# Seven products for eight in the merge's last two branches, and reordered groups, tiles and dummy products around the feed-forwards

### What does this kernel compute?

```python
# first block: four branches yA..yD of width 512, merged under gates
gates = jax.nn.sigmoid(zG).reshape(bsz, seq, N_BRANCH, D_MODEL)   # zG = x @ w_in_first[gate columns]
merged = jnp.zeros((bsz, seq, D_MODEL), F32)
for n, yb in enumerate((yA, yB, yC, yD)):
    merged = merged + gates[:, :, n] * (yb @ w_branch[layer, n])
mix = merged @ w_out[layer]
x = _layernorm(DEEPNORM_ALPHA * x + mix, ln1_g[layer], ln1_b[layer], dt)
...
x = _layernorm(DEEPNORM_ALPHA * x + moe_out + ple, ln2_g[layer], ln2_b[layer], dt)

# second block: two layers, each with a feed-forward before and behind its mixer
def swiglu(x, w_in, w_out):
    g, u = jnp.split(x @ w_in, 2, axis=-1)
    return (jax.nn.silu(g) * u) @ w_out
h = h + (0.5 * swiglu(rms_norm(h, ffn1_norm[layer]), ffn1_w_in[layer], ffn1_w_out[layer])).astype(h.dtype)
...   # even_mixer in layer 0, odd_mixer in layer 1
h = h + (0.5 * swiglu(rms_norm(h, ffn2_norm[layer]), ffn2_w_in[layer], ffn2_w_out[layer])).astype(h.dtype)
```

### Which lines change?

The last two of the merge's four branches are computed in Strassen's form: eight units of two output tiles, each with a gate product set (4 tiles) and a branch product set (2 tiles), and the weight stream is ordered to fit. In the feed-forwards the last output takes its groups as 1, 2, 4, 4. ScalarE and VectorE share the scaled input tiles in another way (0, 1, 4, 5 and 2, 3, 6, 7). In the first feed-forward ScalarE in place of VectorE writes `x`, and one set of sums is made ahead of the inverse root. Twenty dummy products follow each feed-forward but the last, and six follow each output projection.

```diff
 DOWN_GROUPS = [(q, range(sum(sizes[:n]), sum(sizes[:n + 1])))
-               for q, sizes in enumerate([(4, 4, 2, 1)] * 4) for n in range(4)]
+               for q, sizes in enumerate([(4, 4, 2, 1)] * 3 + [(1, 2, 4, 4)]) for n in range(4)]
...
-    gated_pairs(pairs[EARLY_PAIRS:])
+    gated_pairs(pairs[EARLY_PAIRS:2 * DT])
+    for n in (2, 3):
+        for d in range(DT // 2):
+            per_out("w_in_first", None, kx, [g0 + n * D + d * P, g0 + n * D + (d + DT // 2) * P])
+            per_out("w_branch", (0, n), range(WT), [d * P, (d + DT // 2) * P])
...
+        units = [(n, q) for n in (2, 3) for q in range(DT // 2)]
...
         def _(pe):
-            gated.tensor(pe, rest)
-            gated.end(pe)
+            for i, (n, q) in enumerate(units):
+                yb = K.y_branch[:, n]
+                products.tensor(pe, 2 * i, 4, lambda k: x[:, k, 0:H], lambda k: x[:, few + k, 0:H], lambda k: x[:, few + k, H:T],
+                                lambda k: x_sums[:, 0, k, :], lambda k: x_sums[:, 1, k, :], lambda k: x_sums[:, 3, k, :], lambda k: x_sums[:, 2, k, :],
+                                t_ready=xt_ready if i == 0 else None)
+                products.tensor(pe, 2 * i + 1, 2, lambda k: yb[:, k, 0:H], lambda k: yb[:, 2 + k, 0:H], lambda k: yb[:, 2 + k, H:T],
+                                lambda k: y_sums[:, 0, k, :], lambda k: y_sums[:, 1, k, :], lambda k: yb[:, k, H:T], lambda k: y_fourth[:, k, :],
+                                t_ready=yt_ready if q == 0 else None)
...
         def _(act):
-            gated.scalar(act, rest)
+            for i in range(len(units)):
+                products.scalar(act, 2 * i)
+                act.wait_ge(products.free.sem, products.free.start + 2 * i + 1)
+                act.activation(gated.gate[:, :, :], products.blocks(), ACT.Sigmoid).then_inc(*gate_made.post())
+                products.scalar(act, 2 * i + 1)
...
-            gated.vector(dve, rest)
+            products.vector_sums(dve, 0, 0, 4)
+            right_sums(dve, (x[:, 0:few, :], x[:, few:DT, :]), [x_sums[:, i] for i in range(3)], H, xt_ready, t3=x_sums[:, 3])
+            for i, (n, q) in enumerate(units):
+                if q == 0:
+                    right_sums(dve, (K.y_branch[:, n, 0:2, :], K.y_branch[:, n, 2:4, :]), [y_sums[:, 0], y_sums[:, 1], y_fourth], H, yt_ready)
+                products.vector_sums(dve, 2 * i + 1, 24 * i + 16, 2)
+                products.vector(dve, 2 * i, 2 * i)
+                if i + 1 < len(units):
+                    products.vector_sums(dve, 2 * i + 2, 24 * (i + 1), 4)
+                dve.wait_ge(*gate_made.take())
+                products.vector(dve, 2 * i + 1, 2 * i + 1)
+                dve.tensor_tensor(out=gated.prod[:, :, :], in0=products.blocks(), in1=gated.gate[:, :, :], op=ALU.mult).then_inc(*product_made.post())
+                dve.wait_ge(*product_made.posted())
+                both = merged[:, q:q + few + 1:few, :]
+                dve.tensor_tensor(out=both, in0=both, in1=gated.prod[:, :, :], op=ALU.add).then_inc(*summed_up.post())
+                dve.wait_ge(*summed_up.posted())
...
+            act.wait_ge(*ln.scaled.posted())
             for j in range(DT):
-                act.wait_ge(*x_written.take())
+                act.activation(K.x[:, j, META:T2], total[:, j, :], ACT.Identity, bias=col("ln2_b", j)).then_inc(*x_written.post())
+                act.wait_ge(*x_written.posted())
                 K.rms.square(act, j)
...
+            if not last:
+                idle_products(K, 7, 20)
...
-                for j in range(few):
+                for j in (0, 1, few, few + 1):
                     act.activation(xg[:, j, :], K.x[:, j, t0:T2], ACT.Copy, scale=K.col(gain, layer * DT + j)).then_inc(*x_half.post())
...
-                for j in range(few, DT):
+                for j in (2, 3, few + 2, few + 3):
                     dve.tensor_scalar(xg[:, j, :], K.x[:, j, t0:T2], K.col(gain, layer * DT + j), None, ALU.mult).then_inc(*rms.hn_ready.post())
...
                 products.vector(dve, 2 * q, 2 * q)
                 if first is not None and q == 0:
+                    products.vector_sums(dve, 2, 32, 4)
                     rms.inverse_root(dve)
...
         stream_linear(K, pe, DT, lambda k: y[:, k, t0:T2], n_in, T2 - t0, ready, free, x_ready=x_ready)
+        idle_products(K, 7, 6)
```

More of the change, by code:

```diff
@@ L1826, in merge_and_router @@
         gated, merged = K.gated, K.gated.merged
-        rest = 4 * DT - gated.begun
+        assert gated.begun == 2 * DT
+        units = [(n, q) for n in (2, 3) for q in range(DT // 2)]
+        H, few = T1 // 2, DT // 2
         merged_ready, o_ready, o_free = (new_signal(K, "mg_" + n) for n in ("merged", "out_ready", "out_free"))
@@ L1831, in merge_and_router @@
         ln = LayerNorm(K, st, "l1", x, 6, 7, 1e-5)
+        by_four = lambda ap: flat(ap).rearrange("p (i n) -> p i n", i=4)
+        products = SevenProducts(K, st, "merge", T1, 0, left=(by_four(K.ple[:, :, :]), by_four(ln.sq[:, :, :])), side="right")
+        x_sums = flat(K.x_rows[:, :, :]).rearrange("p (i k t) -> p i k t", i=4, k=few)
+        y_sums = K.xs[:, :].rearrange("p (i k t) -> p i k t", i=2, k=2)
+        y_fourth = K.xt[:, 0:2, :]
+        xt_ready, yt_ready, gate_made, product_made, summed_up = \
+            (new_signal(K, "mg_" + n) for n in ("x_sums_ready", "y_sums_ready", "gates_made", "product_made", "summed_up"))
         rw, rb = sb("w", [P, DT, NE]), sb("bias", [P, NE])
@@ L2407, in _, with add_squares @@
             dve.wait_ge(*ln.scaled.posted())
[L2409 to L2415, removed]
+        def add_squares(dve):
+            for j in range(1, DT - 2):
+                K.rms.add(dve, j)
+        swiglu(K, "ffn1_norm_2", 0, xg, spare=(flat(ln.sq[:, :, :]), flat(K.moe[:, :, :]), flat(total[:, :, :])), add_squares=add_squares, hn_here=hn_here)
 class RmsOfX:
@@ L2509, with __init__ @@
 class SevenProducts:
-    def __init__(self, K, st, name, T, helped, units=FFT):
+    def __init__(self, K, st, name, T, helped, left=None, side="left"):
         self.K, self.T, self.H, self.helped = K, T, T // 2, helped
-        self.left = st.enter_context(K.nc.sbuf_tensor(name + "_left_sums", [P, 2, 4, 4 * P], F32))
-        self.out = st.enter_context(K.nc.sbuf_tensor(name + "_blocks", [P, 6 + 1, self.H], F32))
+        if left is None:
+            both = st.enter_context(K.nc.sbuf_tensor(name + "_left_sums", [P, 2, 4, 4 * P], F32))
+            left = both[:, 0], both[:, 1]
+        self.left = left
+        self.out = st.enter_context(K.nc.sbuf_tensor(name + "_blocks", [P, 6 + 1, self.H], F32, side=side))
         self.left_ready, self.left_helped, self.first, self.first_kept, self.upper, self.done, self.free, self.chain = \
@@ L2528, in sums @@
         w11, w12, w21, w22 = self.K.weights.blocks(eng, self.at + at, n, self.seen.setdefault(done.sem, set()))
-        s1, s2, s3, s4 = (self.left[:, g % 2, i, 0:n * P] for i in range(4))
+        s1, s2, s3, s4 = (self.left[g % 2][:, i, 0:n * P] for i in range(4))
         eng.tensor_tensor(out=s1, in0=w21, in1=w22, op=ALU.add).then_inc(*done.post())
@@ L2534, in sums @@
             few, lo, hi = DT // 2, slice(0, self.H), slice(self.H, self.T)
-            eng.wait_ge(*first_ready.take(few))
+            eng.wait_ge(*first_ready.take(2))
+            eng.wait_ge(*second_ready.posted())
             eng.tensor_tensor(out=t[:, 0], in0=x[:, 0:few, hi], in1=x[:, 0:few, lo], op=ALU.subtract).then_inc(*t_ready.post())
@@ L2539, in sums @@
         if right is not None:
-            eng.wait_ge(*second_ready.posted())
+            eng.wait_ge(*first_ready.take(2))
             eng.wait_ge(*t1_ready)
@@ L2569, in tensor @@
         (w11, w12, w21, w22), held = K.weights.take_blocks(pe, n, self.seen.setdefault(self.done.sem, set()))
-        s = self.left[:, g % 2]
+        s = self.left[g % 2]
         def product(b, c, left, right, opens, closes, signal=None):
@@ L2626, in upper_blocks, with blocks @@
         dve.wait_ge(*self.chain.posted())
+    def blocks(self):
+        return self.out[:, 0:4, :].rearrange("p (a b) t -> p a (b t)", a=2)
     def lower_blocks(self, u):
@@ L2637, in vector, with right_sums @@
         dve.wait_ge(*self.free.posted())
-def right_sums(eng, x, t, H, done, second_ready=None):
+def right_sums(eng, x, t, H, done, second_ready=None, t3=None):
     first, second = x
@@ L2648, in right_sums @@
     eng.wait_ge(*done.posted())
-    eng.tensor_tensor(out=first[:, :, hi], in0=second[:, :, hi], in1=first[:, :, hi], op=ALU.subtract).then_inc(*done.post())
+    eng.tensor_tensor(out=first[:, :, hi] if t3 is None else t3, in0=second[:, :, hi], in1=first[:, :, hi], op=ALU.subtract).then_inc(*done.post())
     eng.tensor_tensor(out=t[1], in0=second[:, :, hi], in1=t[0], op=ALU.subtract).then_inc(*done.post())
@@ L2652, in right_sums, with swiglu @@
     eng.tensor_tensor(out=t[2], in0=second[:, :, lo], in1=t[1], op=ALU.subtract).then_inc(*done.post())
```

(17 more changed lines are left out.)

### What did one profiled run look like?

One profiled execution on the slowest core, in us unless ns is written; L12 is line 12 of the kernel. 1 busy time (PEld: TensorE's weight loads), 2 busy tenths in 40 slices (PEclk: granted clock), 3 DMA queues, 4 the chain that ended last, 5 costly groups with the idle time before them and its releaser, 6 DMA issues.

```text
span 2816.4 us, 43438 instructions
## 1 busy us (share of the span) xinstructions
PE 2727.2 (97%) x17855; PEld 1924.6 (68%) x17856; DVE 1342.1 (48%) x2792; ACT 431.5 (15%) x868; POOL 192.7 (7%) x244
## 2 busy tenths in 40 slices
PE   8999999999999999999998999999999999998998
PEld 7967778733333333333335999777799999976998
DVE  2645441222232232223225876452387687645885
ACT  1232420211111111111112000122110010013100
POOL 0000000000000000000001220000022012000220
PEclk9999999999999999999999999999999999998999
DMA  5133235579999999999997445322244444431440
GB/s 215 62 108 108 102 127 224 209 301 429 428 429 429 429 428 428 429 428 428 429 428 307 152 160 182 121 102 87 90 150 177 153 150 155 176 145 61 173 157 16
DMA packets 50013, 655.62 MB, mean 233 GB/s; under 512 B 6000, under 2 KB 8192, under 8 KB 10960
## 3 DMA queue, kind: packets, MB, share of 16 engines
q1 hardware_dynamic: 45408, 638.71, 56.6%
q0 software_dynamic: 3312, 13.80, 1.4%
q10 hardware_dynamic: 1152, 1.05, 0.1%
HBM read 652.49 MB, written 1.05 MB: 232 GB/s over the span
## 4 chain that ended last, share of the span: by engine, by line
PE 81%; DMA 13%; DVE 3%; ACT 1%; issue 1%; DVEq 0%; SPq 0%; ACTq 0%; PEldq 0%
PE bank L348 67%; DMA weight_ring<-weight_stream 12%; PE bank L2089 2%; PE bank L1156 2%; PE bank L2081 1%; PE bank L2103 1%; PE bank L2123 1%; PE bank L2111 1%; DVE mlstm_qk L1529 0%; DMA first_weight_ring<-weight_stream 0%; PE bank L3352 0%; PE bank L2881 0%; PE bank L3331 0%; PE bank L2096 0%; PE bank L716 0%
## 5 line engine op out<-in xcount | busy, mean ns | idle before, releaser
L348 PE MATMUL bank<-weight_ring,expert_x_slots_t 128*64 128x512 f32 x2048 | 458.9, 598 | 9.9 <-DMA weight_ring<-weight_stream 9.9
L348 PEld LDWEIGHTS bank<-weight_ring,expert_x_slots_t 128*64 128x64 f32 x2048 | 139.3, 137 | 324.2 <-issue 276.4
L348 PE MATMUL bank<-x,first_weight_ring 128*128 128x256 f32 x1248 | 285.8, 385 | 16.3 <-DMA first_weight_ring<-weight_stream 8.6
L348 PEld LDWEIGHTS bank<-x,first_weight_ring 128*128 128x128 f32 x1248 | 237.6, 192 | 55.8 <-issue 17.7
L348 PE MATMUL bank<-weight_ring,expert_hidden_slots_t 128*64 128x512 f32 x1024 | 233.8, 598 | 0.0
L2259 DVE TENSOR_SCALAR expert_gate_part<-bank 128x512 f32<-128x512 f32 x32 | 22.1, 692 | 377.1 <-PE bank L348 377.1
L348 PE MATMUL bank<-ffn_x_sums,ffn_left_sums 128*128 128x136 f32 (+1 forms) x1408 | 191.1, 279 | 0.9 <-DVE ffn_left_sums L2530 0.9
L348 PE MATMUL bank<-ffn_x_gained,weight_ring 128*128 128x136 f32 (+1 forms) x1408 | 182.2, 283 | 9.5 <-ACT ffn_x_gained L2723 7.9
L348 PE MATMUL bank<-ffn_x_gained,ffn_left_sums 128*128 128x136 f32 (+1 forms) x1408 | 190.3, 278 | 0.0
L348 PEld LDWEIGHTS bank<-ffn_x_gained,weight_ring 128*128 128x128 f32 x1408 | 173.4, 194 | 11.3 <-issue 10.6
L348 PEld LDWEIGHTS bank<-ffn_x_sums,ffn_left_sums 128*128 128x128 f32 x1408 | 175.4, 191 | 1.7 <-DVE ffn_left_sums L2530 1.3
(11 more groups left out here) (670 smaller groups left out, 3564.5 us busy)
## 6 DMA issues: line engine op xcount, KB each, us to landing
weight_ring<-weight_stream SPq DMA_DIRECT2D x276, 2048.0 KB, 17.1
first_weight_ring<-weight_stream SPq DMA_DIRECT2D x27, 2048.0 KB, 7.6
ple_gate_w<-in_ple_gate_w POOLq DMA_DIRECT2D x1, 4096.0 KB, 17.3
first_weight_ring<-weight_stream SPq DMA_DIRECT2D x4, 512.0 KB, 12.2
x<-x_t SPq DMA_DIRECT2D x2, 512.0 KB, 7.0
out_t<-x ACTq DMA_DIRECT2D x8, 128.0 KB, 2.0
c_ret_ret_q<-const_ret_q POOLq DMA_DIRECT2D x1, 544.0 KB, 5.1
c_ret_ret_k<-const_ret_k POOLq DMA_DIRECT2D x1, 544.0 KB, 5.8
```

What stands on the lines that cost most here:

```text
L348: ins = K.nc.tensor.matmul(out, lhsT, rhs, start=start, stop=stop)
```

### How fast was the old version?

| | |
|---|---|
| time, median of 3 runs | 2820.29 us (2819.88 to 2822.23) |
| the profiled execution's own time | 2818.21 us |
| its span | 2816.4 us |
| TensorE matmuls, busy | 2727.2 us (97%) |
| TensorE weight loads, busy | 1924.6 us (68%) |
| VectorE, busy | 1342.1 us (48%) |
| ScalarE, busy | 431.5 us (15%) |
| chain that ended last: TensorE / DMA / VectorE | 81% / 13% / 3% |
| mean granted TensorE clock | 0.984 |

### What was predicted before the run?

TensorE was taken to bound every stage touched, busy 97% of the span. Merge -7, first feed-forward -1, stalls +10.6, lower clock +3.5 and shorter tail -1.4 gave +4.7 us: 2825 us, range 2816 to 2832.

### Faster or slower?

Run time stayed within half a per cent, up by 0.18%.

The changed kernel took 2821.89 us (median of 20 runs, 2819.53 to 2826.24) beside 2817.10 us for the kernel before on the same chips (median of 20 runs, 2812.61 to 2822.23). The ratio is 1.0018 with a 95% interval from 1.0011 to 1.0024: slower by 0.18%, 4.8 us. The profiled execution of the changed kernel has a span of 2821.7 us; the one of before had 2816.4 us.

What follows compares the result with a forecast made beforehand.

Steps and rivals of the forecast that it cites:

- The stall: Last output of the feed-forwards: TensorE waits 3.1 us in three and 1.3 us in the last, 10.6 us in all.
- The shorter end: End of the feed-forwards: only the last keeps its tail, 1.4 us shorter; elsewhere the twenty dummies outlast it.
- The clock behind the stall: Behind the waits in the feed-forwards' last output: a lower clock, such as follows a gap, costs about 3.5 us.
- the way to the other side: Feed-forwards: no low clock behind the stall, full speed at every boundary, 1.5 us each, about 2814 us; over 0.2% faster: 0.17.
- The merge: Merge: seven products for eight save 10.4 us, about 3 us come back through VectorE, a gain of 7 us.
- The dummies: Boundaries behind feed-forwards: twenty dummies (4.4 us) cost 0.9 us a boundary and return about as much by the clock.
- The first feed-forward's stall: First feed-forward: TensorE's stall for sums goes, a gain of 1 us.

### Why the time came out near the forecast, and which terms were off

The kernel got 4.8 us slower (2817.10 to 2821.89 us, 0.18%; forecast 2825 us, 4.7 us above the 2820.29 us that three runs had given for the kernel before). That the difference came out within 0.1 us is luck, since its terms missed on both sides; that the loss has the size of a stall and a low clock less the merge's gain is not. The main cause is the order 1, 2, 4, 4 of the last output's groups in the feed-forwards: with that order alone undone the changed kernel took 2808.07 us, 13.8 us less. The wait that this order makes and the low clock behind it come in three of the four feed-forwards, each of which took 4.8 to 5.0 us more in the trace. Against it stands the new merge, worth 6.2 us (uncertain by some 4 us): with it alone undone the kernel took 2828.04 us in five runs. These two leave 7.6 us; the 2.8 us between that and the measured 4.8 us were not isolated. The traces put them in the begins of the two mixers (1.4 and 1.5 us shorter) and of the second and third feed-forward (1.0 us each), all at full clock behind dummies, in the first feed-forward (0.8 us) and in the middle of the odd mixer (2.7 us), against boundaries that the dummies make longer: about 1 us behind each of three feed-forwards, 1.1 and 1.4 us behind the two mixers.

- The stall. The forecast was that VectorE's work at the end of an output, 5.6 us, stands in its program ahead of the next group's sums, and that a short group does not cover it: 3.1 us idle in three feed-forwards, 1.3 us in the last. The trace of the changed kernel has 3.22 us and 1.31 us. That the reason is VectorE's order was shown by making those sums ahead of the output's end: the kernel took 2810.06 us, and the wait moved to the four-tile group, 1.1 us long. The shorter end pays for the stall only in the last feed-forward, which took the same as before (211.48 beside 211.38 us); there the forecast was 1.3 us lost and 1.4 us won.

- The clock behind the stall. Forecast 3.5 us for all; with thirteen dummy products in each of the three long stalls the kernel took 2817.49 us, 4.4 us less, and the granted clock there went from 0.53 to 1.00. Behind the 1.3 us stall of the last feed-forward it stayed at 1.00. The Trainium skill, "TensorE: Matmul & The Clock Gate", section "What's actually happening", puts it as "the default state is throttled, and activity releases the throttle"; the filled stall agrees. With this falls half of the way to the other side that the forecast named, 2814 us if no low clock followed the stall; its other half, full clock at every boundary behind dummies, came, but did not pay (below).

- The merge. Forecast: of an eighth less work, 10.4 us, 3 us come back and 7 us are kept. Measured: 6.2 us by the undone merge, 3.3 us in the trace between the same products. VectorE kept up, as forecast (66.09 us busy of 71.00 us). The step that failed is that a product costs by its columns alone. The 192 products of 256 columns took 0.433 us each, the 324 of 128 columns 72.64 us, 0.224 us each, not 0.217. Over 336 products that is 2.5 us, so 8 us were there to be won. (The Trainium skill, "TensorE: Matmul & The Clock Gate", section "Wait — 56ns, not 53.3ns?", gives N / 2.4 GHz + about 2.5 ns from one matmul to the next at full clock. If a float32 product counts as four of them, an estimate from that figure is 0.2233 us for 128 columns and 0.4367 us for 256; the trace agrees within 1%.) TensorE waits 1.2 us for the first sums in the merge, and at its end 2.52 us for VectorE's last blocks, product and sum, where it waited 1.22 us before. Left out was what follows: behind that gap the projection's first two tiles ran at a clock of 0.82 and took 8.86 us, not 7.14 us. Of 8 us, 1.2 for the first sums, 1.3 for the longer end and 1.7 for the clock leave 3.8, beside the 3.3 us of the trace. That last loss does not come in every execution: without any dummies, which changes nothing ahead of this place, the same tiles took 7.17 us at a clock of 1.00 in both profiled executions. The timeline of that end in the changed kernel:

```profile
496.19 0.61 PE L352 MATMUL bank<-expert_x_slots_t,first_weight_ring 128*128 128x128 f32 x4
...
497.34 0.42 DVE L2681 TENSOR_TENSOR merge_blocks<-merge_blocks,bank 128x256 f32<-128x256 f32 x1
497.80 0.69 DVE L1984 TENSOR_TENSOR merge_product<-merge_blocks,merge_gate 128x512 f32<-128x512 f32 x1
498.52 0.69 DVE L1987 TENSOR_TENSOR merge_merged<-merge_merged,merge_product 128x512 f32<-128x512 f32 x1
...
499.32 8.86 PE L352 MATMUL bank<-merge_merged,first_weight_ring 128*128 128x256 f32 x32 [2.52 <-DVEq L1989]
```

  TensorE's last products end at 496.8, VectorE's sum at 499.2. Another 3.4 us up to the first expert came with a higher clock in the router (0.86 over its 16 us, beside 0.58 over the 16 us of before). With the merge undone the stretch took 59.78 us, 1.8 us less than before although the program up to there is the same; so that part is a difference between executions, and 1.6 us are left that the new merge may have brought.

- The dummies. The forecast had the twenty behind a feed-forward cost 0.9 us a boundary and return as much. In the trace the boundary behind the second feed-forward takes 5.5 us from the last product to the next stage's first (4.4 before), since the dummies end 2.5 us later than VectorE; behind it the third feed-forward's first stretch is 1.0 us shorter, and both mixers' begins 1.4 to 1.5 us. The six behind each mixer had no term: in front of the second feed-forward they cost 1.1 us and its first stretch was 1.0 us shorter, in front of the last they cost 1.4 us and returned nothing. Without any dummies TensorE sat idle for 2.9 us at the boundary behind the second feed-forward (4.4 before, which is the shorter end that the dummies hide), and the kernel took 2822.41 us, 0.5 us more: no difference. The later claim, written with that experiment, that twenty dummies waste 4 us, fell by its median.

- The first feed-forward's stall. Forecast 1 us less. The wait is gone from the trace, and the stage grew 5.0 us, where 4.7 us of stall and clock and 1.1 us of boundary make 5.8: about 0.8 us were won.

- The rest. The forecast had nothing for the odd mixer, which was 2.8 us shorter up to the begin of the last feed-forward. Its begin is 1.5 us shorter, its middle 2.7 us, and its end 1.4 us longer by the six dummies. 1.6 us of the middle are four products between attention steps that ran at a higher clock (1.99 us in place of 3.60 us); what raised the clock there was not tested. This stood against the merge's missing microsecond and the stall's extra one, so the sum came out nearer than its terms.

### What carries over to other kernels?

Before making the first of several groups short, read what the engine that prepares the next group still has to finish behind the previous output: the short group must cover that, or the next preparation must be issued ahead of it. A wait of TensorE costs more than its length where the clock falls behind it (3.2 us cost 4.7 us here), and a transform that halves the products' columns saves less than its count of columns says: here half the columns cost 0.224 us beside 0.433 us for all. Price each part of a combined change alone: here one part was worth about 6 us and another cost 14 us, and the sum looked like nothing.

### What did the runs show of the hardware?

- Not every gap lowers the clock, and the same gap may or may not. After 3.22 us idle in the last output it was 0.53, after 2.52 us idle behind the merge 0.82 over the next 9.3 us, and after 1.3 us idle in the last feed-forward it stayed full. In both profiled executions of the kernel without dummies it stayed at 1.00 behind that same gap at the merge and behind 2.9 us in front of the third feed-forward, but was 0.72 over the 6 us behind gaps of 2.7 and 3.2 us in front of the mixers.
- The kernel without dummies has executions near 2810 us and near 2823 us on one chip, ten of twelve near 2823 us; the kernel with dummies and the old group order stayed between 2806.0 and 2812.7 us. The longer ones had a mean granted clock of 0.982 to 0.983, the shorter ones 0.988 and 0.990. Where in the kernel they lose it stays open, since both profiles fell outside the usual kind.
- A product of 128 columns in float32 took 0.224 us and one of 256 columns 0.433 us at full clock, so two halves cost 3.5% more than a whole.
